# Sums of the keys' squares: rounded two-part products, one head at a time, with raw weight slots in the ring of the split

**Trace summary.** How to read it: one execution, slowest core, us unless ns; L and a number is a source line. 1 busy time by engine, 2 the same in 40 slices (tenths; PEclk the granted TensorE clock), 3 DMA queues, 4 the chain that set the end, 5 groups by cost and what they waited for, 6 DMA issues and landing times.

```text
span 675.3 us, 8492 instructions; the slowest of 8 cores (668.0 to 675.3 us)
## 1 busy us (share of the span) xinstructions
PE 627.4 (93%) x3316; PEld 463.7 (69%) x3316; DVE 520.9 (77%) x547; ACT 474.2 (70%) x532; POOL 44.8 (7%) x39
## 2 busy tenths in 40 slices
PE   8999899988999999999989997899898998889876
PEld 8999456667888888856546554666666666567655
DVE  3896998796444464687678998978988979799975
ACT  4666778794655555567786976777868677898785
POOL 0000401003010000000000313000000000000000
PEclk9889989997999999989988999898998989899998
DMA  8985599995111115899999999999999999999993
GB/s 244 319 270 177 185 311 342 298 319 180 55 63 63 63 64 187 278 326 345 341 351 337 343 339 334 308 333 346 336 339 344 340 344 317 350 343 347 348 311 114
DMA packets 29334, 184.90 MB, mean 274 GB/s; under 512 B 3310, under 2 KB 4079, under 8 KB 8943
## 3 DMA queue, kind: packets, MB, share of 16 engines
q1 hardware_dynamic: 28784, 184.05, 81.2%
q10 hardware_dynamic: 511, 0.32, 0.2%
HBM read 183.83 MB, written 0.52 MB: 273 GB/s over the span
## 4 chain that ended last, share of the span: by engine, by line
PE 66%; DVE 16%; ACT 8%; DMA 6%; issue 3%; POOL 1%; SPq 0%; ACTq 0%; DVEq 0%
PE banks L564 17%; PE banks L566 17%; PE banks L565 17%; DVE w_lo L1270 12%; ACT w_hi L964 5%; DMA raw_keys<-in_w_ple 4%; PE banks L616 4%; PE banks L617 3%; PE banks L744 2%; DMA w_raw<-in_w_ckv 2%; PE banks L712 1%; PE banks L897 1%; PE banks L729 1%; DVE work L1622 1%; PE banks L758 1%
## 5 line engine op out<-in xcount | busy, mean ns | idle before, releaser
L1270 DVE TENSOR_TENSOR w_lo<-w_raw,w_hi 128x2048 fp32r<-128x2048 f32 (+2 forms) x98 | 213.1, 2182 | 46.4 <-ACT w_hi L964 45.4
L964 ACT ACTIVATE w_hi<-w_raw 128x2048 fp32r<-128x2048 f32 (+2 forms) x98 | 178.6, 1824 | 51.8 <-PE banks L566 34.0
L616 PE MATMUL banks<-w_hi,u_both 128*128 128x512 f32 x192 | 83.0, 432 | 19.6 <-DVE w_lo L1270 18.2
L617 PE MATMUL banks<-w_lo,u_both 128*128 128x512 f32 x192 | 79.3, 413 | 0.0
L616 PEld LDWEIGHTS banks<-w_hi,u_both 128*128 128x128 f32 x192 | 38.5, 201 | 36.9 <-DVE w_lo L1270 15.7
L1270 DVE TENSOR_TENSOR w_lo<-raw_keys,w_hi 128x2048 fp32r<-128x2048 f32 x22 | 50.1, 2290 | 11.4 <-ACT w_hi L964 11.2
L1270 DVE TENSOR_TENSOR w_lo<-raw_ct,w_hi 128x2048 fp32r<-128x2048 f32 x22 | 50.3, 2297 | 8.3 <-ACT w_hi L964 8.2
L1270 DVE TENSOR_TENSOR w_lo<-raw_queries,w_hi 128x2048 fp32r<-128x2048 f32 x22 | 50.4, 2307 | 7.6 <-ACT w_hi L964 7.4
L564 PE MATMUL banks<-w_hi,u_hi 128*66 128x512 f32 x128 | 52.6, 411 | 0.8 <-DVE u_lo L1656 0.8
L566 PE MATMUL banks<-w_hi,u_lo 128*66 128x512 f32 x128 | 52.4, 409 | 0.0
L565 PE MATMUL banks<-w_lo,u_hi 128*66 128x512 f32 x128 | 52.3, 408 | 0.0
(11 more groups left out here) (281 smaller groups left out, 1393.3 us busy)
## 6 DMA issues: line engine op xcount, KB each, us to landing
w_raw<-in_w_conv SPq DMA_DIRECT2D x27, 1024.0 KB, 10.0
w_raw<-in_w_gate SPq DMA_DIRECT2D x16, 1024.0 KB, 8.2
raw_queries<-in_w_conv SPq DMA_DIRECT2D x11, 1024.0 KB, 10.2
w_raw<-in_w_ple SPq DMA_DIRECT2D x10, 1024.0 KB, 18.5
raw_ct<-in_w_conv SPq DMA_DIRECT2D x10, 1024.0 KB, 10.9
raw_keys<-in_w_conv SPq DMA_DIRECT2D x10, 1024.0 KB, 10.0
w_raw<-in_w_aout SPq DMA_DIRECT2D x9, 1024.0 KB, 5.9
w_raw<-in_w_kv SPq DMA_DIRECT2D x7, 1024.0 KB, 8.9
```

What stands on the lines that cost most here:

```text
L616: pe.matmul(dst, still[0][:, k, :], mh, start=k == 0, stop=False)
L617: mm = pe.matmul(dst, still[0][:, k, :], ml, start=False, stop=k == KT - 1)
L964: act.activation(w_hi[:, s % RING, 0:WIDTH[s]], raw_slot(s), ACT.Copy).then_inc(weights_hi, 1)
L1270: dve.tensor_tensor(w_lo[:, s % RING, 0:WIDTH[s]], raw_slot(s), f32(w_hi[:, s % RING, 0:WIDTH[s]]), ALU.subtract).then_inc(weights_split, 1)
```

**Starting point.**

| what | value |
|---|---|
| median of 3 runs | 674.62 us (672.05 to 689.04) |
| the profiled execution: time, span of its slowest core | 677.15 us, 675.3 us |
| spans of the cores; granted clock, die 0 and die 1 | 668.0 to 675.3 us; 0.968 and 0.941 |
| busy: TensorE, VectorE, ScalarE, GpSimd | 93%, 77%, 70%, 7% |
| 150 to 160 us (first keys) / 160 to 170 us: TensorE busy, granted clock | 7.79 us, 1.00 / 10.00 us, 0.66 |
| 222 to 250 us (attention): TensorE busy, granted clock, DMA | 28.00 us, 1.00, 77 GB/s |
| 250 to 280 us: TensorE busy, DMA | 29.18 us, 184 GB/s |
| 440 to 500 us: TensorE, VectorE, ScalarE busy, granted clock, DMA | 57.38, 51.37, 44.65 us, 0.94, 337 GB/s |
| DMA, 655 to 660, 660 to 665, 665 to 670 us | 319, 217, 26 GB/s |
| one value product after another (128x128, two rounded operands) | 245.31 to 245.37 us |
| the values of a group of four heads, the 48 products | 245.22 to 248.16 us |
| 48 products of a mix (c_hi, pT_hi 128x264), start to start | 0.12 us each |
| ScalarE, 128x512: square of keys, rounding of keys; exponent 66x512 | 597, 594 ns; 815 ns |

**Reference program.**

```python
kv = (rmsnorm(c_kv, kv_norm_g) @ w_kv_up).reshape(bsz, s_len, N_HEADS, QK_NOPE + V_HEAD)
k_nope, v = kv[..., :QK_NOPE], kv[..., QK_NOPE:]
k = jnp.concatenate([k_nope, k_rope_h], axis=-1)
q = apply_rope_tail(rmsnorm(q, qn_g), cos, sin)
k = apply_rope_tail(rmsnorm(k, kn_g), cos, sin)      # needs the sum of squares of each key, per head
o = causal_block_attention(q, k, v).reshape(bsz, s_len, ATT_WIDTH)
return (jax.nn.silu(gate) * o) @ w_out
```

**Change tried.** The squares of one head (no longer of a pair) are written by ScalarE as float32, rounded by ScalarE to `sq_hi`, and GpSimd subtracts to get `sq_lo`. TensorE sums each with a 2-column block of rounded ones, eight products a head, into the bank that held the head's keys; the even head's sum stands between the two scores of the step, the odd head's at the step's end. Key weights are split one head at a time (128 x 512) into the first half or the second half of ring entry 1, value weights into entry 0. The freed pieces `w_lo[1]`, `w_hi[2]` and `w_lo[2]` serve as raw slots for the first three slots of the output projection. The second of these is split in four parts in the last step.

```diff
--- before.py
+++ after.py
@@ -79,11 +79,28 @@
 CT_HOMES, KEY_HOMES, QUERY_HOMES, SCORE_HOMES = (RAW, RAW + 1), (RAW + 2, RAW + 3), (RAW + 4, RAW + 5), (RAW + 6,)
 HOMES = RAW + 7
 
-_a = FIRST["aout_first"]
-RAW_BUFFER = [_s % RAW for _s in range(_a + 6)]
-RAW_BUFFER += [*CT_HOMES, *KEY_HOMES, *QUERY_HOMES, RAW_BUFFER[_a + 1], *SCORE_HOMES, RAW_BUFFER[_a + 2]]
+
+RING_HOMES = (HOMES, HOMES + 1, HOMES + 2)
+FIRST_OUT = (FIRST["aout_first"], FIRST["aout_first"] + 1)
+THIRD_OUT = FIRST["aout"]
+RING_HOME = dict(zip((*FIRST_OUT, THIRD_OUT), RING_HOMES))
+
+RAW_BUFFER, _turn = [], 0
+while _turn < FIRST["kv_last"] + 1 - len(FIRST_OUT) + RAW - 1:
+    _s = len(RAW_BUFFER)
+    RAW_BUFFER.append(RING_HOME[_s] if _s in RING_HOME else _turn % RAW)
+    _turn += _s not in RING_HOME
+RAW_BUFFER += [*CT_HOMES, RAW_BUFFER[FIRST["kv_last"]], *KEY_HOMES, *QUERY_HOMES, *SCORE_HOMES]
 while len(RAW_BUFFER) < SLOTS:
     RAW_BUFFER.append(RAW_BUFFER[-HOMES])
+
+
+ENTRY = [_s % RING if _s < FIRST["kv"] else (_s + 1) % RING for _s in range(SLOTS)]
+for _s in FIRST_OUT:
+    ENTRY[_s] = 1
+COUNT = np.cumsum([_n not in ("kv", "kv_last") for _n in STAGE_OF]).tolist()
+
+HI_COUNT = [_c - (_s >= FIRST_OUT[1]) for _s, _c in enumerate(COUNT)]
 RAW_LOADS, RAW_BEFORE, _last = [], [], {}
 for _s, _b in enumerate(RAW_BUFFER):
     RAW_BEFORE.append(_last.get(_b))
...
@@ -251,8 +267,10 @@
             return made
 
         w_raw = sb("w_raw", [P, RAW, SLOT])
-        w_hi = sb("w_hi", [P, RING, SLOT], F32R)
-        w_lo = sb("w_lo", [P, RING, SLOT], F32R)
+        R = overlay("ring_region", [("w_hi", [P, RING, SLOT], F32R), ("w_lo", [P, RING, SLOT], F32R)],
+                    [("gap", 4 * 2 * SLOT), ("raw_hi2", [P, SLOT], F32), ("gap", 4 * SLOT), ("raw_lo1", [P, SLOT], F32),
+                     ("raw_lo2", [P, SLOT], F32)])
+        w_hi, w_lo = R["w_hi"], R["w_lo"]
 
 
         B = overlay(
...
@@ -464,11 +491,21 @@
                     sp.dma_start(x_tiles(a, b), A["x"][a:b].rearrange("k p n -> p k n")).then_inc(x_loaded[c], 16)
                 if s == OWN_BEFORE_SLOT:
                     sp.dma_start(x_own[:], A["x_own"]).then_inc(own_loaded, 16)
-                if RAW_BEFORE[s] is not None:
-                    sp.wait_ge(weights_split, RAW_BEFORE[s] + 1)
+                before = RAW_BEFORE[s]
+                if before in KV_SLOT.values():
+                    what, g = KV_ORDER[[KV_SLOT[i] for i in KV_ORDER].index(before)]
+                    if what == "k":
+                        sp.wait_ge(key_weights_split, (g + 1) * GROUP)
+                    else:
+                        sp.wait_ge(value_weights_split, g + 1)
+                elif before is not None:
+                    sp.wait_ge(weights_split, COUNT[before])
+                elif s in RING_HOME:
+
+                    wait_used(sp, FIRST["kv"] - (2 if s == FIRST_OUT[0] else 1))
                 elif RAW_BUFFER[s] in CT_HOMES:
 
-                    sp.wait_ge(weights_used, KV_SLOT["k", GROUPS - 1] + 1)
+                    sp.wait_ge(k_done, HEADS)
                 elif RAW_BUFFER[s] in KEY_HOMES + QUERY_HOMES:
 
                     sp.wait_ge(scores_done, HEADS)
...
@@ -545,6 +582,9 @@
             copy_queries(2)
             copy_queries(3)
             for p in range(PAIRS):
+                for h in (2 * p, 2 * p + 1):
+                    pool.wait_ge(squares_hi, h + 1)
+                    pool.tensor_tensor(sq_lo[:], squares[:, 0, :], f32(sq_hi[:]), ALU.subtract).then_inc(squares_split, 1)
                 root(K_ROOT + p, r_k[:], var_k[:].rearrange("p h t -> p (h t)"))
             root(E_ROOT[0], r_e[0:TOK, 0:1], var_e[0:TOK], TOK)
             for j in range(CHUNKS):
...
@@ -680,44 +720,41 @@
                 for n in range(LT):
                     w = slice(n * QCOLS, (n + 1) * QCOLS)
                     mm = three(banks[0:TOK, d % 2, 0:QCOLS], (cqT_hi[:, n, :], cqT_lo[:, n, :]),
-                               (w_hi[:, s % RING, w], w_lo[:, s % RING, w]), n == 0, n == LT - 1)
+                               (w_hi[:, ENTRY[s], w], w_lo[:, ENTRY[s], w]), n == 0, n == LT - 1)
                 mm.then_inc(weights_used, 1)
                 if i in QUERY_TURNS_AFTER:
                     turn_queries(0, QUERY_TURNS_AFTER[i])
 
             def keys(h):
 
-                s = KV_SLOT["k", h // GROUP]
-                if h % GROUP == 0:
-                    pe.wait_ge(weights_split, s + 1)
+                pe.wait_ge(key_weights_split, h + 1)
+                kw_hi, kw_lo = key_weights(h)
                 if h >= 2:
 
                     pe.wait_ge(k_split, h - 1)
-                if h >= 2 and h % 2:
-
-                    pe.wait_ge(var_ready, K_ROOT + h // 2)
+                if h >= 2:
+
+                    pe.wait_ge(*((var_ready, K_ROOT + h // 2) if h % 2 else (even_var, h // 2)))
                 for n in range(LT):
-                    w = slice(n * CHUNK + h % GROUP * P, n * CHUNK + (h % GROUP + 1) * P)
-                    mm = three(banks[:, K_BANK + h % 2, :], (w_hi[:, s % RING, w], w_lo[:, s % RING, w]),
+                    w = slice(n * P, (n + 1) * P)
+                    mm = three(banks[:, K_BANK + h % 2, :], (kw_hi[:, w], kw_lo[:, w]),
                                (cT_hi[:, n, :], cT_lo[:, n, :]), n == 0, n == LT - 1)
-                mm.then_inc(weights_used if h % GROUP == GROUP - 1 else k_done, 1)
-
-            def key_sum(p, m):
-
-                if m == 0:
-                    pe.wait_ge(k_squared, 2 * p + 2)
-
-                    pe.wait_ge(k_split, 2 * p + 2)
-                i, t = divmod(m, TT)
-                mm = pe.matmul(banks[:, SUMS_BANK, m:m + 1], squares[:, i, t * P:(t + 1) * P], ones[:, 0:1],
-                               start=True, stop=True)
-                if m == 2 * TT - 1:
-                    mm.then_inc(sums_done, 1)
-
-            def score(h, p):
-
-
-                between = h % 2 and p < PAIRS
+                mm.then_inc(k_done, 1)
+
+            def key_sum(h):
+
+                pe.wait_ge(squares_split, h + 1)
+
+                pe.wait_ge(k_split, h + 1)
+                pe.wait_ge(k_squared, h + 1)
+                for t in range(TT):
+                    dst, tok = banks[:, K_BANK + h % 2, 2 * t:2 * t + 2], slice(t * P, (t + 1) * P)
+                    pe.matmul(dst, sq_hi[:, tok], ones_r[:], start=True, stop=False)
+                    mm = pe.matmul(dst, sq_lo[:, tok], ones_r[:], start=False, stop=True)
+                mm.then_inc(sums_done, 1)
+
+            def score(h):
+
                 i, q = h % 2, slice(0, TOK)
                 pe.wait_ge(root_ready, K_ROOT + h // 2 + 1)
                 if h >= 2:
...
@@ -852,17 +884,19 @@
                     if p - 1 in VALUE_AT:
 
                         pe.wait_ge(values_taken, VALUE_AT[p - 1] + 1)
-                    score(2 * (p - SCORE_LAG), p)
-                    score(2 * (p - SCORE_LAG) + 1, p)
-                if p == 0:
-                    for m in range(2 * TT):
-                        key_sum(p, m)
+                    score(2 * (p - SCORE_LAG))
+                if p < PAIRS:
+                    key_sum(2 * p)
+                if 0 <= p - SCORE_LAG < PAIRS:
+                    score(2 * (p - SCORE_LAG) + 1)
                 if p in VALUE_AT:
 
                     pe.wait_ge(r_copied, min(HEADS, 2 * p))
                     values(VALUE_AT[p])
                 if p in MIX_AT:
                     mix(MIX_AT[p], min(HEADS, 2 * p))
+                if p < PAIRS:
+                    key_sum(2 * p + 1)
                 if p == STEPS - 1:
                     first_out(1)
             values(GROUPS - 1)
...
@@ -945,14 +979,30 @@
             def prefetch(upto):
 
                 for s in range(hi_next[0], min(upto + 1, SLOTS)):
-                    if s >= RING:
-
-                        act.wait_ge(weights_used, s - RING + 1)
+                    if STAGE_OF[s].startswith("kv"):
+                        continue
+                    if s == FIRST_OUT[0]:
+
+                        act.wait_ge(k_done, HEADS)
+                    elif s == FIRST_OUT[1]:
+
+                        wait_used(act, FIRST_OUT[0])
+                    elif s == THIRD_OUT:
+
+                        act.wait_ge(weights_split, COUNT[FIRST_OUT[1]])
+                    elif s == THIRD_OUT + 1:
+
+                        act.wait_ge(values_done, GROUPS)
+                    elif s == THIRD_OUT + 2:
+                        wait_used(act, FIRST_OUT[1])
+                    elif s >= RING:
+
+                        wait_used(act, s - RING)
...
@@ -961,9 +1011,42 @@
                         act.activation(w_hi[:, 0, CKV:2 * CKV], raw_slot(s)[:, CKV:], ACT.Copy).then_inc(weights_hi, 1)
                         continue
                     act.wait_ge(raw_loaded[RAW_BUFFER[s]], 16 * RAW_LOADS[s])
-                    act.activation(w_hi[:, s % RING, 0:WIDTH[s]], raw_slot(s), ACT.Copy).then_inc(
```

(147 more changed lines are left out.)

91 lines of the change are left out of this document (57 added, 34 removed).

**Effect.** New time over old: 1.0598, so slower.

The changed kernel took 713.19 us (712.54 to 714.54, four runs): 1.0598 times the kernel before (95% interval 1.0538 to 1.0657), about 40 us more, and outside the range that was predicted. Timed again later, beside new runs of the kernel before, it took 700.49 us, 1.0422 times that kernel (1.0402 to 1.0443), which took 672.54 us: 28 us more. In all four runs of the first timing two or four cores held a granted clock of 0.92 to 0.93 over the run (the others 0.96 to 0.97), as in single slower runs of the kernel before too (719.22 us with two cores at 0.80 and two at 0.84), so the 28 us, and not the 40 us, are what the change itself is shown to cost.

The account below looks back on a forecast made before the run. TensorE was taken to bound attention, and the weight stream the time afterwards up to the last 12 us. From 674.6 us, 3 us more in attention and 4 us returned gave about 673.5 us, range 664 to 683 us.

Parts of the forecast that it names:

- TensorE sets the pace in attention: Attention: TensorE was taken to bound the time, busy 28.0 of 28 us from 222 to 250 us.
- Sixteen rounded sums: Attention, each pair's sums: 0.96 us at 0.06 us each instead of 1.48 us, saving 4 us over eight pairs.
- About 2 us of new idle time in each of steps 0, 1 and 2: Attention's first three steps: too little work covers the longer chain per head, 6 us of new TensorE idle time.
- the 1.5 to 2.5 us assumed: Attention, chain per head: GpSimd's 128x512 subtraction, estimated from its casts of half that width at 1.4 to 2.0 us.
- the rival: Attention: GpSimd needs 3 us or more and pauses lower the clock, about 683 us; no separate chance given.
- 1 to 2 us at the hand-over to the output projection: End of attention, passing to the output projection: 1 to 2 us of added time expected.
- Two more slots loaded in advance: Output projection: seven slots preloaded instead of five, 2 MB or 6 us of stream; at most 4.0 us of waits returned.

**Why the prediction was wrong.**

The main cause: the squares' low part is made by a chain (square, rounding on ScalarE, subtraction on GpSimd) that stands between one head's sum and the next, and in the first three of attention's ten steps TensorE has too little else to do. It stood idle four times there, for 13.4 us in all (3.75 us of them while GpSimd was still at the queries), and its granted clock fell in each of these steps (0.59, 0.66 and 0.89 in the stretches of 10 us from 155, 175 and 190 us). On one chip the changed kernel took 700.5 us, 699.4 us with float32 sums but the chain kept, and the kernel before 672.5 us. On another, with the sums made in float32 and the chain left out, it took 684.6 us, where the kernel before took 672.8 us. So of 28 us the chain is 15 us, the rounded products themselves some 1 us, within the noise, and the rest of the change together (the splits of the weights, the order, the hand-over to the output projection) 12 us.

The forecast was 3 us more in attention and 4 us back at the end. Measured on one core before and one after, the first keys started 3.2 us earlier, steps 0 to 2 took 16.8 us more, steps 3 to 7 5.0 us more, the last two steps 8.2 us more, and what follows attention 2.2 us more: 29.0 us between the two spans.

- TensorE sets the pace in attention, so that all which lengthens its row of work lengthens the kernel: that was right. Nearly all of the loss lay there: attention itself became 30 us longer.
- Sixteen rounded sums for 0.96 us instead of 1.48 us, 4 us saved over eight pairs: wrong. A rounded sum of two columns with 128 x 128 weights followed the last one after 0.11 us, not 0.06 us; eight took 0.81 us, sixteen 1.6 us. The 0.06 us had been read from value products, whose weights have 66 columns where these have 128. The recorded loads of the weights take 0.19 us with 128 columns and 0.14 us with 66; that they make the difference fits these rows, but no run tested it. Nothing was saved.
- About 2 us of new idle time in each of steps 0, 1 and 2, 6 us in all: the step that failed most, by size. The place and the chain were right, and GpSimd's subtraction took 1.28 us, less than the 1.5 to 2.5 us assumed. But the waits were 3.75 and 2.7 us in step 0, 4.2 us in step 1 and 2.7 us in step 2. The 2.7 us of step 0 are the bare chain. Two things were left out. Step 0 has two sums, so two waits, and ahead of its first subtraction stands GpSimd's work on the queries, a root of 2.91 us and a cast: the rounded squares were ready 4.6 us before the subtraction began. Begun at once, it would have ended before TensorE needed it (an estimate from the trace), so the first wait, 3.75 us, is that work's and not the chain's length. In step 1 the second root's spreading (0.59 us), a table load of 1.28 us on ScalarE and the first exponent (0.81 us) stand ahead of the square.
- The clock: it was given to the rival (GpSimd needs 3 us or more and the pauses draw the clock down, about 683 us); in the sum it stood at nothing. No 3 us operation was needed; the waits did it with a subtraction of 1.28 us. With 49 idle products put into the four waits, and the chain as long as ever, the granted clock was 1.00 from 155 to 200 us and the kernel took 691.5 us instead of 700.5 us: 9 us for the clock alone. That the rival's price, some 9 us, was near this is luck, as its condition did not hold. The kernel before, with 18.6 us of waits put into the same steps and nothing else changed, lost 27 us.
- 1 to 2 us at the hand-over to the output projection: too small. Step 9 took 21.2 us instead of 15.6 us, 5.6 us more, and the same with float32 sums (21.1 us). A wait of 3.3 us for the first output slot's low part is followed by twelve products at 1.2 GHz that take 5.1 us where they took 2.8 us. Step 8 took 10.1 us instead of 7.5 us: TensorE stood 1.6 us ahead of the last pair's scores, while GpSimd made their root (1.64 us), and the products after it followed each other after 0.42 us instead of 0.23 us.
- Two more slots loaded in advance give back up to the 4.0 us of waits near the end: not borne out. From the end of step 9 the kernel had 384.7 us to go before and 386.9 us after, and ScalarE still waited for transfers at the end: 7.2 us in all for the loads into two groups of buffers, where the forecast had read 4.0 us, and 2.4 us for a third group. The DMA engines are busy at a share of 1.00 from the end of attention to the last 20 us, and the loads into the keys' buffers, with which this stream sets in, start only when the scores are done: at 266.5 us before and at 297.5 us after. From there it was 403.0 us to the end before and 401.0 us after, so some 2 us may have come back, against 31 us of later start. No run varied the prefetch by itself.
- The first timing gave 713.2 us, 12.7 us more than the later one. That difference is a clock of 0.81 that pairs of cores (in the profile 0 and 1, 6 and 7) had through attention, where the other cores of the same dies had 0.99 to 1.00 and took 693 to 697 us. In each of the four runs of the first timing two or four cores had such a lowered clock (0.92 to 0.93 over the run), in the four runs made later none had. Pairs of cores at a lowered clock were seen with the kernel before as well (0.80 to 0.84 on the four cores of one die over a whole run of 719.2 us), so it is not shown to be the change's work. What brings it is open: neither the waits nor the rounded sums brought it in the runs made later.

My theory that the waits themselves bring the 0.81 got no support from the kernel before with 18.6 us of waits put in, where every core stood at 1.00 again once the waits were over. My rival, that rounded sums bring it, got none from the later timing, where they ran at 0.98 to 1.00. The Trainium skill, "TensorE: Matmul & The Clock Gate", section "Seeing it yourself", names a limiter of peak current that takes a whole die to 13/16 (81.2%) of the clock. The 0.81 agrees with its number; that only two of a die's four cores had it does not agree with the page, and the measurement decides.

**What to carry to other kernels.**

Before a sum or a rounding is split into more stages, write down the whole chain from one use of its buffer to the next, with the work of the other engines that is queued ahead of it (table loads and exponents too), and lay it against what TensorE has to do meanwhile in the emptiest step, not in the average one. Look also at what each engine of the chain still has to do for others at that moment, as GpSimd had the root of the queries. An idle stretch on TensorE can cost its length and then more: here four waits of 2.7 to 4.2 us, 13 us in all, cost 9 us of clock on top. When a loss is suspected to be the clock's, idle products in the gap separate the two in one run.

**What the hardware showed that was not expected.**

- More work made the kernel faster: 49 unused products of 512 columns in TensorE's waits, 691.5 us instead of 700.5 us (on two chips on which the kernel before took 672.8 and 672.5 us).
- A rounded product of two columns costs 0.11 us with 128 x 128 weights at full clock, so high and low part together cost 0.2 us; the float32 one that they replace, in two passes, 0.19 us (1.48 us for eight).
- GpSimd subtracts 128 x 512 in 1.28 us, VectorE a tile of the same size (`c_lo`, c_nat less c_hi) in 0.69 us. That is 1.9 times as long, in line with the "~2×" for operations of two inputs of the Trainium skill, "GPSIMD Engine Reference", section "4.1 Engine selection".
- Two timings of the same changed kernel gave 713.2 and 700.5 us, while the kernel before took 672.05 and 674.62 us in its two best runs beside the first and 672.5 us beside the second; pairs of cores at a granted clock of 0.81, beside cores of the same die at 0.99 to 1.00, make the difference.
